# One decoder step on one core: another order of the first loads, GpSimd's sums later at the entry of the up-projection, the fourth row sum at the block's end, the last tiles finished in turn

## The diff under test

Four places are touched.

At the start, SP loads the second tile right behind the first, then all eight value slices of the first head group, then the third and the fourth tile. The slices 0 to 3 go to the left halves and 4 to 7 to the right halves of the four buffers (`qw_staged`), so none waits for a buffer; ScalarE waits for both slices of a buffer before it reads either. ScalarE's queue loads the gain ahead of the identity. ScalarE's square and DVE's norm of the second tile stand ahead of the four splits and the four low parts.

At the entry, DVE makes the low part of the first weight sum (`summed(0, 0, 1, 5)`) behind the norm of the last small tile and ahead of turning out tile 7, and the low part of the last quarter (`quarter(0, 0, 1, 1, 4)`) behind c11. TensorE's two products that read them wait for the matching counts. GpSimd's sums for block 1 wait for the eighth count of w_lo, the first low part of block 1, which stands just ahead of c21, instead of the seventh count of t_lo_done. In `load_up` the fourth quarter waits for one low part more, in every block.

In the loop, the fourth row sum is a function of its own and stands at the end of the block, behind c22 and the low part that follows it.

At the end, the gain product of tiles 4 to 7 goes into the right half of `fjunk` instead of onto its input and waits for the last addition only; the last step is two halves for each of these tiles, the early half first, and for the last tile each half is stored when it is ready. Tile 6 is finished ahead of the last addition to tile 7.

```diff
@@ -573,6 +573,12 @@
 
 
 
+        def qw_staged(g, part, k):
+            if part:
+                return qw_stage[k % 4][:, 0:2 * GW]
+            half = k // 4 if g == 0 else 0
+            return qw_stage[k % 4][:, half * GW:(half + 1) * GW]
+
         PAIR_GP, PAIR_GA, PAIR_UP = 2, 10, 14
         NPAIR = PAIR_UP + FC
         N_STATE = 2 * NG + 1 + NB
@@ -602,17 +608,16 @@
 
                 q, width = g * 16 + 8 * part + k, (GW, 2 * GW)[part]
                 c0 = PW + g * QKV + (2 * GW, 0)[part]
-                need(sp, qw_lo, q - 3)
-                sp.dma_start(qw_stage[k % 4][:, 0:width], w_in[:, k, c0:c0 + width]).then_inc(qw_in[k % 4], 16)
+                if q >= KC:
+                    need(sp, qw_lo, q - 3)
+                sp.dma_start(qw_staged(g, part, k), w_in[:, k, c0:c0 + width]).then_inc(qw_in[k % 4], 16)
 
             load_xr(0)
-            for k in range(4):
+            load_xr(1)
+            for k in range(KC):
                 load_qw(0, 0, k)
-            load_xr(1)
             load_xr(2)
             load_xr(3)
-            for k in range(4, KC):
-                load_qw(0, 0, k)
             load_xr(4)
             load_xr(5)
             load_qw(0, 1, 0)
@@ -802,7 +807,7 @@
                 load_quarter(f, 1, 0)
                 sp.wait_ge(w_sum, f * 4 + U0)
                 load_quarter(f, 0, 1)
-                sp.wait_ge(w_lo, f * 7 + (U0 - 2))
+                sp.wait_ge(w_lo, f * 7 + (U0 - 1))
                 load_quarter(f, 1, 1)
 
             def load_history(f):
@@ -880,8 +885,8 @@
                 if n == 8:
                     sp.dma_start(ys, fsum[:, :]).then_inc(y_out[i % 3], 16)
                 elif i == NTILE - 1:
-                    for h in range(2):
-                        sp.wait_ge(y_ready, NTILE + h)
+                    for h in (1, 0):
+                        sp.wait_ge(y_ready, NTILE + 1 - h)
                         sp.dma_start(yp[n * P:n * P + P, h * DQ:(h + 1) * DQ], y_tile[n][:, h * DQ:(h + 1) * DQ]).then_inc(y_out[h + 1], 16)
                 else:
                     sp.dma_start(yp[n * P:n * P + P], y_tile[n][:, :]).then_inc(y_out[i % 3], 16)
@@ -1092,7 +1097,7 @@
                 pool.dma_start(cp[:, bass.ds(f, 1)].rearrange("r o a p -> r (o a) p"), cnat[0:2, :, :]).then_inc(cnat_out, 16)
                 pool.dma_start(cs[:, bass.ds(f, 1)].rearrange("r o a p -> r (o a) p"), cnat[2:2 + 2 * NB, :, :])\
                     .then_inc(cnat_out, 16)
-            pool.wait_ge(t_lo_done, U0 + 7)
+            pool.wait_ge(w_lo, U0 + 8)
             sums(1)
             def row_sums(i):
 
@@ -1438,10 +1443,10 @@
                     last = pe.transpose(PS[:, 6, a * P:(a + 1) * P], chist[:, a, :], ident[:, :])
                 last.then_inc(chist_t, 1)
 
-            def product(n, q, slot, bank, blocks=(0, 1)):
+            def product(n, q, slot, bank, blocks=(0, 1), parts=None):
 
                 hi, lo = RIGHT[n]
-                pe.wait_ge(w_lo, q + (U0 + 1))
+                pe.wait_ge(w_lo, q + (U0 + 1) if parts is None else U0 + parts)
                 for k in range(HK):
                     for j, (w, x) in enumerate(((wr_hi, hi), (wr_hi, lo), (wr_lo, hi))):
                         for b in blocks:
@@ -1458,7 +1463,7 @@
                 product(7, 3, 3, 2, (0,))
                 turn_out(8)
                 pe.wait_ge(ht_done[1], 8 + 2)
-                product(5, 5, 1, 7, (0,))
+                product(5, 5, 1, 7, (0,), parts=5)
                 turn_history(0)
                 pe.wait_ge(ht_done[1], 9 + 2)
                 pe.wait_ge(t_lo_done, U0 + 4)
@@ -1467,7 +1472,7 @@
                 product(7, 3, 3, 2, (1,)).then_inc(p_done, 1)
                 pe.wait_ge(c_out, U0 + 1)
                 pe.wait_ge(t_lo_done, U0 + 6)
-                product(4, 4, 0, 0, (0,))
+                product(4, 4, 0, 0, (0,), parts=6)
                 pe.wait_ge(t_lo_done, U0 + 7)
                 product(4, 4, 0, 0, (1,)).then_inc(p_done, 1)
                 pe.wait_ge(c_out, U0 + 2)
@@ -1588,8 +1593,8 @@
                                        ACT.Copy).then_inc(ht_hi[u], 1)
 
 
+            act.dma_start(gb[:, :], io["norm_mix_pre"][0].partition_broadcast(P)).then_inc(gain_in, 16)
             act.dma_start(ident[:, :], io["c_ident"]).then_inc(ident_in, 16)
-            act.dma_start(gb[:, :], io["norm_mix_pre"][0].partition_broadcast(P)).then_inc(gain_in, 16)
             act.wait_ge(pool_set, 1)
             act.activation(rms[:, 0, 0:1], eps[:, 0:1], ACT.Sqrt)
 
@@ -1606,10 +1611,10 @@
             def split_qw(g, part, k):
 
                 width, dst = ((GW, wv_hi), (2 * GW, wqk_hi))[part]
-                act.wait_ge(qw_in[k % 4], g * 64 + 16 * (2 * part + k // 4 + 1))
+                act.wait_ge(qw_in[k % 4], g * 64 + 16 * (2 if g == part == 0 else 2 * part + k // 4 + 1))
                 if k == 0:
                     need(act, (v_done, qk_done)[part], g * NTILE)
-                act.activation(dst[:, k, :], qw_stage[k % 4][:, 0:width], ACT.Copy).then_inc(qw_hi, 1)
+                act.activation(dst[:, k, :], qw_staged(g, part, k), ACT.Copy).then_inc(qw_hi, 1)
 
             def copy_v(g, n):
 
@@ -1659,9 +1664,9 @@
                     exps(g, j - 3)
 
             square(0)
+            square(1)
             for k in range(4):
                 split_qw(0, 0, k)
-            square(1)
             split_turned(0, 0)
             for k in range(4, KC):
                 split_qw(0, 0, k)
@@ -2079,7 +2084,7 @@
             def low_qw(g, part, k):
                 width, hi, lo = ((GW, wv_hi, wv_lo), (2 * GW, wqk_hi, wqk_lo))[part]
                 dve.wait_ge(qw_hi, g * 16 + 8 * part + k + 1)
-                dve.tensor_tensor(lo[:, k, :], qw_stage[k % 4][:, 0:width], hi[:, k, :].bitcast(F32),
+                dve.tensor_tensor(lo[:, k, :], qw_staged(g, part, k), hi[:, k, :].bitcast(F32),
                                   ALU.subtract).then_inc(qw_lo, 1)
 
             def rotate(g, j):
@@ -2179,9 +2184,9 @@
 
             dve.wait_ge(gain_in, 16)
             norm(0)
+            norm(1)
             for k in range(4):
                 low_qw(0, 0, k)
-            norm(1)
             low(0, 0)
             for k in range(4, KC):
                 low_qw(0, 0, k)
@@ -2512,6 +2517,8 @@
                     summed(0, 0, 2, 2)
                     summed(0, 0, 3, 3)
                 renorm(i)
+                if i == 8:
+                    summed(0, 0, 1, 5)
                 if i:
                     out_turned(i - 1)
                 if i == 7:
@@ -2520,8 +2527,6 @@
                     low_t(1, 2, 0)
                     low_t(2, 1, 0)
                     low_t(3, 3, 0)
-            quarter(0, 0, 1, 1, 4)
-            summed(0, 0, 1, 5)
             out_turned(8)
             second_half(7)
             second_half(8)
@@ -2619,15 +2624,17 @@
 
             def row_sums(i):
 
-                a11, a21, a12, a22 = (cact[x][:, c * DQ:(c + 1) * DQ] for x in range(2) for c in range(2))
+                a11, a21, a22 = cact[0][:, 0:DQ], cact[0][:, DQ:TP], cact[1][:, DQ:TP]
                 dve.wait_ge(act_ready, i * 2 + 2)
                 dve.wait_ge(row_out, i * 16 + ROW_OUT)
                 dve.tensor_tensor(row_sum[:, 0, :], a21, a22, ALU.add).then_inc(row_step, 1)
                 dve.tensor_tensor(row_sum[:, 2, :], a11, a21, ALU.subtract).then_inc(row_step, 1)
                 dve.wait_ge(row_step, i * 4 + (ROW_STEP + 1))
                 dve.tensor_tensor(row_sum[:, 1, :], row_sum[:, 0, :], a11, ALU.subtract).then_inc(row_step, 1)
+
+            def last_row_sum(i):
                 dve.wait_ge(row_step, i * 4 + (ROW_STEP + 3))
-                dve.tensor_tensor(row_sum[:, 3, :], a12, row_sum[:, 1, :], ALU.subtract).then_inc(row_step, 1)
+                dve.tensor_tensor(row_sum[:, 3, :], cact[1][:, 0:DQ], row_sum[:, 1, :], ALU.subtract).then_inc(row_step, 1)
 
             def up(f, r, first=False, last=False, pair=None):
 
@@ -2641,6 +2648,7 @@
                     low_t(5, 2, 1)
                     low_t(6, 3, 1)
                     c11(f)
+                    quarter(0, 0, 1, 1, 4)
                     low_t(4, 4, 0)
                     low_t(7, 4, 1)
                     with_p6(f)
@@ -2673,6 +2681,8 @@
                 c22(f, first)
                 if not last:
                     low_weights(f * 7 + 9, (7 * r + 9) % 4, ws_sum[1][:, :, :])
+                if pair and pair[1]:
+                    last_row_sum(pair[0])
             up(0, 0, first=True)
             dve.wait_ge(x2_out, 16 * NTILE + U0)
             with dve.Fori(0, (FC - 2) // 4) as i:
@@ -2692,6 +2702,7 @@
             gated_up(FC // 2 - 1, 1)
             low_down(4)
             row_sums(FC // 2 - 1)
+            last_row_sum(FC // 2 - 1)
 
             def left(t):
                 return y_tile[t][:, 0:DQ], y_tile[t][:, DQ:D], y_tile[4 + t][:, 0:DQ], y_tile[4 + t][:, DQ:D]
@@ -2761,19 +2772,29 @@
             def final_rows(n):
 
```

(24 more changed lines are left out.)

## What the kernel has to compute

```python
h = rmsnorm(x, g_mix_pre)
z = h @ w_in                      # pooling input, q/k/v of three head groups, two gates
merged = sigmoid(gate_p) * (pool_mixer(z) @ w_branch_pool) + sigmoid(gate_a) * (attention(z) @ w_branch_attn)
x = x + rmsnorm(merged @ w_out, g_mix_post)
up = rmsnorm(x, g_ffn_pre) @ ffn_w_up          # 1024 -> 2 x 2816
c = causal_depthwise_conv(up, width=3) + bias
act = gelu(c[..., :2816]) * c[..., 2816:]
x = x + rmsnorm(act @ ffn_w_down, g_ffn_post)
```

## The kernel as it stood

| | us |
|---|---|
| three runs | 1488.59, 1487.4, 1488.48 |
| median | 1488.48 |
| the profiled execution | 1488.31 |
| its span in the trace | 1486.6 |
| TensorE busy | 1448.3 (97%) |
| its weight loads (PEld) | 1339.0 (90%) |
| DVE busy | 1018.5 (69%) |
| ScalarE busy | 583.9 (39%) |
| GpSimd busy | 478.9 (32%) |

### Profiler output for the unedited kernel

One profiled execution on the slowest core, in us unless ns is written; L12 is line 12 of the kernel. 1 busy time (PEld: TensorE's weight loads), 2 busy tenths in 40 slices (PEclk: granted clock), 3 DMA queues, 4 the chain that ended last, 5 costly groups with the idle time before them and its releaser, 6 DMA issues.

```text
span 1486.6 us, 25388 instructions
## 1 busy us (share of the span) xinstructions
PE 1448.3 (97%) x9396; PEld 1339.0 (90%) x9396; DVE 1018.5 (69%) x1584; ACT 583.9 (39%) x1067; POOL 478.9 (32%) x405
## 2 busy tenths in 40 slices
PE   7999999999999999999998999999999999999997
PEld 6889999999999999988878999999999998777786
DVE  6576475566687652156687888888888888556586
ACT  7234133233333341134354344344434435334353
POOL 1124234241376648204423424433442441000000
PEclk9999999999999999999999999999999999999999
DMA  7234455462344348626434666675763326875572
GB/s 272 63 100 143 127 161 198 143 190 59 100 147 126 113 156 307 229 85 212 159 117 159 230 216 230 224 234 191 256 228 119 109 69 210 303 264 175 164 228 88
DMA packets 159880, 256.58 MB, mean 173 GB/s; under 512 B 18115, under 2 KB 112065, under 8 KB 157487
## 3 DMA queue, kind: packets, MB, share of 16 engines
q1 hardware_dynamic: 146023, 209.74, 44.3%
q0 software_dynamic: 13488, 45.15, 7.8%
q10 hardware_dynamic: 288, 0.59, 0.1%
HBM read 202.23 MB, written 97.41 MB: 202 GB/s over the span
## 4 chain that ended last, share of the span: by engine, by line
PE 76%; DVE 12%; issue 6%; ACT 3%; DMA 1%; DVEq 0%; ACTq 0%; SPq 0%
PE PS L1448 17%; PE PS L1276 16%; PE PS L1517 13%; PE PS L1171 9%; PE PS L1404 5%; PE PS L1152 4%; DVE wr_lo L2486 2%; PE PS L1228 2%; PE PS L1200 1%; PE PS L1525 1%; PE PS L1214 1%; PE PS L1376 1%; PE PS L1133 1%; DVE cacc L2601 1%; DVE cact L2616 1%
## 5 line engine op out<-in xcount | busy, mean ns | idle before, releaser
L1448 PE MATMUL PS<-h_lo,wr_hi 128*128 128x264 f32 x1056 | 216.7, 285 | 0.0
L1448 PEld LDWEIGHTS PS<-h_lo,wr_hi 128*128 128x128 f32 x1056 | 165.1, 189 | 0.0
L1448 PE MATMUL PS<-h_hi,wr_hi 128*128 128x264 f32 x704 | 147.8, 290 | 13.0 <-DVE cext L2566 12.3
L1448 PE MATMUL PS<-t_hi,wr_hi 128*128 128x264 f32 x704 | 149.4, 290 | 3.2 <-issue 2.3
L1448 PE MATMUL PS<-t_hi,wr_lo 128*128 128x264 f32 x704 | 145.3, 284 | 0.0
L2540 DVE TENSOR_TENSOR down_lo<-down_stage,down_hi 128x1024 fp32r<-128x1024 f32 x77 | 92.5, 1221 | 63.4 <-ACT down_hi L1930 62.9
L1448 PEld LDWEIGHTS PS<-h_hi,wr_hi 128*128 128x128 f32 x704 | 109.5, 189 | 18.9 <-DVE wr_lo L2486 10.9
L1930 ACT ACTIVATE down_hi<-down_stage 128x1024 fp32r<-128x1024 f32 x77 | 81.0, 1058 | 112.3 <-PE PS L1525 67.0
L1517 PE MATMUL PS<-down_hi 128*128 128x512 f32 x308 | 120.7, 392 | 0.1
L1517 PE MATMUL PS<-down_lo,down_hi 128*128 128x512 f32 x308 | 120.6, 391 | 0.0
L1517 PE MATMUL PS<-down_hi,down_lo 128*128 128x512 f32 x308 | 120.4, 391 | 0.0
(11 more groups left out here) (347 smaller groups left out, 3684.4 us busy)
## 6 DMA issues: line engine op xcount, KB each, us to landing
tw_stage<-in_ffn_w_up SPq DMA_DIRECT2D x88, 256.0 KB, 4.5
out_k_s<-in_cache_k_w SPq DMA_DIRECT2D x8, 2044.0 KB
out_v_s<-in_cache_v_w SPq DMA_DIRECT2D x8, 2044.0 KB
qb<-zs SPq DMA_DIRECT2D x24, 512.0 KB, 5.4
acts<-cact POOLq DMA_DIRECT2D x22, 528.0 KB, 9.5
w_pair<-in_ffn_w_down SPq DMA_DIRECT2D x22, 512.0 KB, 4.7
wsum<-w_pair POOLq DMA_DIRECT2D x22, 512.0 KB, 4.6
asum<-row_sum POOLq DMA_DIRECT2D x11, 1024.0 KB, 6.5
```

Of the source, the lines that this page charges most:

```text
L1448: last = pe.matmul(PS[:, bank + b, 0:BH], w[slot][:, k, :], x[:, k, b * BH:(b + 1) * BH], start=(k == 0 and j == 0), stop=(k == HK - 1 and ...
```

## Measured

The edit saved 0.53% of the run time.

The changed kernel takes 1480.31 us (median of five, 1480.06 to 1481.14) against 1488.57 (1487.4 to 1488.71): a ratio of 0.9947, with a 95% interval of 0.9934 to 0.9961. That is 8.3 us faster; 10.2 were forecast, a ratio of 0.9931, just outside the interval. Its profiled execution took 1481.14 us, with a span of 1479.2.

A forecast was written before the change was run, and what follows sets the result against it. TensorE works nearly throughout, so only its waits can be won, the largest in the up-projection being for c21 (12.3 us). Start 2.0 + entry 3.3 + loop 3.5 + end 1.4 = 10.2 us: 1478.1 us, range 1472.5 to 1482.0 (own 1476 to 1480.5).

The forecast's parts named there:

- The start: First tiles: earlier second tile and first value product, plus a shorter first slot of 24 products; 2.0 us, bounds 1.2 and 2.4.
- So the first value product comes 1.3 us earlier: Start: second tile lands at 7.0 to 7.5, its turn follows the first's; first value product at 12.9 instead of 14.20.
- I put 0.7 of this down to the idleness just before and count it as won: Start: first slot of 24 products lasted 3.84 us, the second 3.12; less idleness before it wins 0.7.
- From there on TensorE sets the pace, and the gain is kept: Start, after the first slot: third tile's load stays covered, so the start's 2.0 us last.
- The entry: Up-projection's entry: GpSimd's later sums leave DVE undisturbed, c21 comes 2.5 us earlier; gain 3.3 us, bounds 4.1 and 1.8.
- The term for the clock: Entry: with 1.4 of the 3.2 us stall left, the clock stays up behind it, saving TensorE 1.6 us.
- The loop: Ten blocks with row sums: GpSimd goes first, c21 gains 0.35 us in each; 3.5 us, bounds 8.8 and -2.5.
- the first rival: Loop: DVE comes ahead of GpSimd in ten blocks, the stall vanishes, 8.8 instead of 3.5; 1472.8 us, chance 0.11.
- The end: Behind the last product: DVE waits only for the factor, ends at 1482.55 instead of 1483.98; 1.4 us, bounds 0.8 and 1.5.
- The second rival: Start 1.2, entry 1.8 as the clock falls, loop 3.5, end 0.8: 7.3 us gained, 1481.0 us; chance 0.20.
- The third: Rival, loop: GpSimd stretches the moved row sum, delaying line 2601 in ten blocks; -2.5 instead of 3.5, 1484.1 us; chance 0.06.
- the fourth: Rival, loop: the fourth quarter's weight load lands late, GpSimd's sums wait, 12.5 us lost; 1494.1 us, chance 0.04.

The follow-up runs named there:

- all_again: The changed kernel run once more with no edit: 1480.15 us, profiled execution 1478.25.
- end_only: The kernel before with the change's end alone: 1486.98 us, ratio 0.9987.
- loop_only: The kernel before with the fourth row sum moved to the block's end alone: 1484.24 us, ratio 0.9965.
- row_sum_late: dve_first with the fourth row sum moved once more, behind c12 of the next block: 1473.06 us, ratio 0.9892.
- dve_first: The changed kernel, but in blocks with row sums GpSimd's second sum waits for DVE's low part: 1476.92 us, ratio 0.9922.
- start_only: The kernel before with the change's start alone: 1488.99 us, ratio 1.0001.
- best: row_sum_late plus 30 products of zeros on TensorE ahead of its wait for the identity: 1473.03 us, ratio 0.9895.
- entry_only: The kernel before with the change's entry alone: 1484.36 us, ratio 0.997; profiled execution 1489.38.

## Looking back

### Why the prediction was right or wrong

**The start: wrong**, from 2.0 forecast to about nothing. Two of its steps failed. "So the first value product comes 1.3 us earlier" counted on a load at 7.0 to 7.5 and followed DVE's queue alone. The second tile's load landed at 8.19, and DVE was through the second norm at 11.18 and through the four low parts at 12.54. ScalarE was just as late: it waits for two slices of each buffer and starts the four splits only at 10.15; the split of the first turned tile stands behind them (11.58 to 12.59). Then comes DVE's low part of that tile, and the product is at 13.90, 0.3 earlier. An earlier load alone helps little: in all_again it landed at 7.86, DVE then waited for ScalarE, and the product came at 13.78:

```profile
12.50 1.22 DVE L2070 TENSOR_TENSOR hT_lo<-PS,hT_hi 128x1024 fp32r<-128x1024 f32 x1 [0.31 <-ACT hT_hi L1587]
```

And "I put 0.7 of this down to the idleness just before and count it as won" expected a faster pace from less idleness. The pause ahead of the second turn did fall, from 2.02 to 0.87 us, and the slot grew to 5.29. (The 0.7 also compared unlike things: the 3.84 run to the next turn and hold its wait of 0.24, the 3.12 are the products' own time.) In the kernel before the slot's length cost nothing, because the third tile's turn waited for its norm, done at 17.98; the slow products lay under that wait. The change brings the norm forward to 16.70 and so lays them bare: at the upper level of the clock the start is worth 1.4 us (all_again), at the lower it costs 1.1. The old start is not safe from it: in end_only its slot took 4.83, and the third turn came 0.86 later than in the kernel before. "From there on TensorE sets the pace, and the gain is kept" was right, and holds for a loss too.

**The entry: right in place and mechanism**, sized 0.7 too low. C21 came 2.6 us earlier against 2.5, the waits are 1.05 and 0.50 against 1.4 and 0.8. At the second product of block 1 (790.97 for 793.29, with the 1.1 lost at the start) the gain is 3.4, as forecast; the rest comes in the next 40 us, where the kernel before has one more wait for c21, 0.27 at 808.80. The term for the clock, though, rested on one execution: in loop_only the clock stayed up behind the old stall, which was worth 1.2 us there. What the entry gives without that is 2.8. In the four traces with the old entry the clock falls behind the wait for c21 in two (before and end_only), in the ten with the new entry in none. In six of these ten, all_again among them, it falls some 8 us earlier instead; a window of all_again:

```profile
773.00:777.00 4.00, 4.00 (x23) 4.00 (x22) 4.00 (x5) 1.85 (x3) 0.00 (x0) 0.57 0.18 49
```

That costs nothing: TensorE comes later to the place where it waits for c21, and its wait there is 0 to 0.34 instead of 1.05.

**The loop: right**, 3.1 for 3.5. GpSimd came first by 0.12, and DVE ended 0.31 us earlier instead of 0.35. The rule of the Trainium skill (SBUF — State Buffer, section "SBUF: two separate sides"), that the one who starts first keeps the port for the whole instruction, gave the right answer in all ten blocks of the changed kernel. The price of the first rival, 8.8, was near the worth of the stall (row_sum_late, without it, gives 10.5), and wrong as what comes of DVE being first: dve_first made it first and got 5.8, since c12 was late next. "A stall goes, say what is late next" was not asked of that rival.

**The end: right**, 1.4 for 1.4, alone (end_only) and in the whole (1.5 in both traces).

**The sum** of 10.2 is that of the execution all_again, 1478.25 us for 1478.1, which is luck: there the start falls short by 0.6, and the entry gives 0.8 more than forecast. The median lies 2.2 higher, inside the forecast's own range by 0.2 us, and only because the entry made up for a part of the start. The times of the two traced executions differ almost wholly at the start, 2.5 us of the 2.8 between their spans. The second rival (1481.0) was nearer to the median, but not by its mechanism: it put the start at 1.2 and the entry at 1.8, and they were worth about 0 and 4.0. The third did not come: line 2637 takes 0.68 to 0.69 every time. Nor did the fourth: no sum of GpSimd waits for a weight quarter in the changed kernel.

### What to carry to other kernels

A slow stretch costs only what isn't covered; before taking its length as a gain, look for the wait that ends together with it, and before removing that wait, ask what it was covering. Where two engines share a port, look at who starts first and by how much, and turn the order with a wait on the one that has time; then look at the next operation that they both meet at. A drop of the clock seen in one trace is a price to be checked in a second trace, not a sure gain.

### What the runs showed of the hardware

The pace of TensorE at the start rises at different times in executions of the same code: the slot of 24 products took 5.29, 4.24, 4.62, 5.29 and 2.96 us with the new start (after, start_only, dve_first, row_sum_late, all_again), and 3.8 to 4.8 with the old one. TensorE had been idle until 8.3 to 8.7 us in all of them. The Trainium skill (TensorE: Matmul & The Clock Gate, section "What's actually happening") says that what watches TensorE's activity runs freely and doesn't start with the kernel, so that the moment of the rise depends on how the work falls on it; that the slots differ agrees with it, and no run here shows it by itself. The granted clock reads 1.00 in that stretch in the profile of before and after; the distances of the products (0.21 against 0.12 us) are what shows the lower level. In best, where the granted clock does read 0.53, the same products are 0.21 apart (14.14 and 14.35), so 0.21 is their pace at the lower of the two levels (1.2 and 2.4 GHz).

The order at the port isn't always that of the earlier trace rows. In one block of the profiled execution of entry_only GpSimd's first sum came through between DVE's first and second row sum, though it started 0.74 us behind the former, as in the other blocks:

```profile
994.72 0.68 DVE L2625 TENSOR_TENSOR row_sum<-cact,cact 128x512 f32<-128x512 f32 x1
995.32 2.00 DVE L2626 TENSOR_TENSOR row_sum<-cact 128x512 f32<-128x512 f32 x1
997.24 1.78 DVE L2628 TENSOR_TENSOR row_sum<-row_sum,cact 128x512 f32<-128x512 f32 x1
999.05 1.66 DVE L2630 TENSOR_TENSOR row_sum<-cact,row_sum 128x512 f32<-128x512 f32 x1
1000.64 1.75 DVE L2486 TENSOR_TENSOR wr_lo<-tw_stage,wr_hi 128x512 fp32r<-128x512 f32 x1
...
995.46 1.30 POOL L1038 TENSOR_TENSOR ws_sum<-tw_stage 128x512 f32<-128x512 f32 x1
...
1003.13 0.80 PE L1448 MATMUL PS<-h_hi,wr_hi 128*128 128x264 f32 x2 [3.28 <-DVE cext L2566]
```

and the window behind it (columns as in the earlier trace rows):

```profile
1004.00:1006.00 2.00, 2.00 (x11) 2.00 (x11) 1.56 (x5) 0.81 (x1) 0.00 (x0) 0.50 1.00 373
```

From there the two alternate, four DVE operations in a row take 1.66 to 2.00 us, TensorE waits 3.28, its clock goes to 0.50, and the block costs 5.3 us. In the other nine blocks DVE's row sums, issued back to back, kept the port and GpSimd's first sum took 2.0 to 2.3. What decides between the two at equal distances was not found.

A second of the ten executions of entry_only took 1489.08 us, where the other eight took at most 1485.06. In the same series 5 of 21 executions of the kernel before (1491.22 to 1492.89) and 3 of 12 of start_only (1491.68 to 1493.11) stand off in the same way from the rest, which took at most 1489.46. They were not traced, so that they had such a block is not shown.
